# Half of a normalised convolution output transposed by DMA instead of TensorE, in a decoder layer on eight cores

### Which function is being tuned?

```python
def parallel_conv_mixer(h, w_mix_in, conv_a_w, conv_b_w, conv_b_b, ln_b_g, ln_b_b, w_mix_out):
    u = jnp.einsum("bsd,dc->bsc", h, w_mix_in)                      # D 1024 -> 2560
    b_a, c_a, v_a, glu_v, glu_g = jnp.split(u, [512, 1024, 1536, 2048], axis=-1)
    y_a = b_a * causal_dwconv(c_a * v_a, conv_a_w)                  # 3 taps, 512 channels
    z = glu_v * jax.nn.sigmoid(glu_g)
    z = causal_dwconv(z, conv_b_w) + conv_b_b                       # 31 taps, 512 channels
    y_b = jax.nn.silu(layernorm(z, ln_b_g, ln_b_b))
    y = jnp.concatenate([y_a, y_b], axis=-1)                        # (B, S, 1024)
    return jnp.einsum("bsc,cd->bsd", y, w_mix_out)

def reference(...):
    x = x + rmsnorm(parallel_conv_mixer(rmsnorm(x, mix_pre_g), ...), mix_post_g)
    x = x + rmsnorm(memory_cross_attention(rmsnorm(x, xa_pre_g), mem_n, ...), xa_post_g)
    x = x + rmsnorm(swiglu_ffn(rmsnorm(x, ffn_pre_g), ...), ffn_post_g)    # hidden 2816
    return x
```

### What does the change do?

The first half (h = 0, blocks 0 to 7) is no longer transposed on TensorE. SyncE issues one transposing DMA for each of its 8 blocks, as soon as VectorE has normalised it, from `zc` to `yb`; ScalarE then applies the silu in place in `yb`. The second half stays on TensorE, one unit behind each of the first four `b_unit`s. ScalarE now writes `cat` of unit 4 before any silu, and the eight silus come in another order around `cat` of unit 5.

```diff
         TO = [("x", n) for n in XT[:-2]] + [("x", n) for n in XT[-2:]]
-        TO += [("n", 0, c) for c in range(4)] + [("n", 1, c) for c in range(4)]
+        TO += [("n", 1, c) for c in range(4)]
...
+        YBI = order([(1, 0), (1, 1), (0, 0), (0, 1), (0, 2), (0, 3), (1, 2), (1, 3)])
...
             def n_t(h, c):
...
-                t8(("n", h, c), block, 128, (a_yb, 4 * h + c + 1)).then_inc(p_nt, 1)
+                t8(("n", h, c), block, 128, (a_yb, YBI[(1, c)])).then_inc(p_nt, 1)
...
             def outproj(b):
...
-                    q.wait_ge(a_yb, 4 * (b // 8) + c + 1)
+                    q.wait_ge(a_yb, YBI[(b // 8, c)])
...
             for u in range(4):
-                n_t(u // 2, 2 * (u % 2))
-                n_t(u // 2, 2 * (u % 2) + 1)
                 b_unit(u)
+                n_t(1, u)
...
             def yb_ev(h, c):
-                q.wait_ge(p_nt, 4 * h + c + 1)
-                e.activation(out=yb[:, c, h * 1024:(h + 1) * 1024], in_=tbv(TBANK[("n", h, c)]), func=AF.Silu,
+                out = yb[:, c, h * 1024:(h + 1) * 1024]
+                if h:
+                    q.wait_ge(p_nt, c + 1)
+                else:
+                    q.wait_ge(s_tr[5], 16 + 16 * P // 2)
+                e.activation(out=out, in_=tbv(TBANK[("n", h, c)]) if h else out, func=AF.Silu,
                              scale=sm[:, SM_LNG + c:SM_LNG + c + 1],
                              bias=sm[:, SM_LNB + c:SM_LNB + c + 1]).then_inc(a_yb, 1)
...
             kv_ev(1, 0)
             kv_ev(1, 1)
-            for c in range(4):
-                yb_ev(0, c)
             conv_a(4)
             yb_ev(1, 0)
             yb_ev(1, 1)
+            yb_ev(0, 0)
+            yb_ev(0, 1)
             conv_a(5)
+            yb_ev(0, 2)
+            yb_ev(0, 3)
             yb_ev(1, 2)
             yb_ev(1, 3)
...
             edge(3)
-            q.wait_ge(p_nt, 8)
+            q.wait_ge(p_nt, 4)
+            q.wait_ge(s_tr[5], 16 + 16 * P // 2)
             for j in range(3, 7):
                 load_gu(j)
...
+            for r in range(P // 2):
+                q.wait_ge(d_ln, r + 1)
+                e.dma_start_transpose(out=yb[:, :, r * 128:(r + 1) * 128], in_=zc[:, r, :]).then_inc(s_tr[5], 16)
             q.wait_ge(d_ya, 7)
```

### What does the profiler show before the change?

How to read it: one execution, slowest core, us unless ns; L and a number is a source line. 1 busy time by engine, 2 the same in 40 slices (tenths; PEclk the granted TensorE clock), 3 DMA queues, 4 the chain that set the end, 5 groups by cost and what they waited for, 6 DMA issues and landing times.

```text
span 862.2 us, 13027 instructions; the slowest of 8 cores (859.4 to 862.2 us)
## 1 busy us (share of the span) xinstructions
PE 836.6 (97%) x4548; PEld 411.8 (48%) x4548; DVE 389.0 (45%) x563; ACT 278.3 (32%) x611; POOL 128.7 (15%) x263
## 2 busy tenths in 40 slices
PE   4999999999899999999999999999999999999996
PEld 2655576655444444444444444444444444444442
DVE  3556349565668887775412242322223313221122
ACT  3455312272555665543212122221122211111111
POOL 5233002011223322232100020000000000000000
PEclk9899999999999999999999999999999999999999
DMA  8987549966951444439999344220342102300011
GB/s 194 278 154 145 99 80 162 171 115 147 237 118 50 122 125 121 120 101 196 195 201 170 71 145 125 73 38 1 110 122 63 48 1 86 121 2 0 1 49 74
DMA packets 55506, 95.48 MB, mean 111 GB/s; under 512 B 36721, under 2 KB 36721, under 8 KB 54290
## 3 DMA queue, kind: packets, MB, share of 16 engines
q0 software_dynamic: 7632, 36.54, 25.5%
q1 hardware_dynamic: 47810, 58.11, 23.5%
HBM read 103.38 MB, written 16.78 MB: 139 GB/s over the span
## 4 chain that ended last, share of the span: by engine, by line
PE 90%; issue 3%; ACT 3%; DVE 3%; DMA 1%; POOL 1%; DVEq 0%; ACTq 0%; POOLq 0%
PE pp L423 87%; PE pp L433 2%; DMA xa<-x 1%; DVE xc L1083 1%; ACT jk L879 1%; ACT jk L886 1%; DVE hs L1083 0%; ACT pb L929 0%; ACT pbe L929 0%; DVE tm L1086 0%; ACT jk L911 0%; DVE pT L1233 0%; ACT jk L802 0%; DVE pbe L1225 0%; DVE xd L1083 0%
## 5 line engine op out<-in xcount | busy, mean ns | idle before, releaser
L423 PE MATMUL pp<-h3a,wgu 128*128 128x512 bf16 x704 | 152.9, 379 | 0.0
L423 PE MATMUL pp<-h3b,wgu 128*128 128x512 bf16 x704 | 152.3, 379 | 0.0
L1086 DVE TENSOR_TENSOR actb<-pp,sg 128x512 bf16<-128x512 f32 x83 | 57.4, 692 | 198.9 <-PE pp L423 198.9
L944 ACT ACTIVATE sg<-pp 128x512 f32<-128x512 f32 x83 | 49.6, 597 | 215.6 <-PE pp L423 215.6
L1086 DVE TENSOR_TENSOR tm<-pp,G 128x512 f32<-128x512 f32 x96 | 64.5, 689 | 113.0 <-PE pp L423 104.1
L423 PE MATMUL pp<-wda,actb 128*128 128x512 bf16 x512 | 113.1, 379 | 0.0
L879 ACT ACTIVATE jk<-pp 128x512 bf16<-128x512 f32 x96 | 57.5, 599 | 169.2 <-PE pp L423 151.8
L423 PEld LDWEIGHTS pp<-h3b,wgu 128*128 128x128 bf16 x704 | 68.8, 98 | 83.1 <-issue 0.3
L423 PEld LDWEIGHTS pp<-h3a,wgu 128*128 128x128 bf16 x704 | 68.9, 98 | 82.8
L423 PEld LDWEIGHTS pp<-wda,actb 128*128 128x128 bf16 x512 | 50.1, 98 | 60.4
L1420 POOL TENSOR_SCALAR st<-st 128x1 f32<-128x1 f32 x48 | 19.5, 407 | 331.6 <-ACT jk L879 331.5
(11 more groups left out here) (132 smaller groups left out, 820.5 us busy)
## 6 DMA issues: line engine op xcount, KB each, us to landing
xd<-x SPq DMA_DIRECT2D x28, 512.0 KB, 7.0
wgu<-w_gu POOLq DMA_DIRECT2D x22, 512.0 KB, 16.4
xc<-x SPq DMA_DIRECT2D x16, 512.0 KB, 5.6
x<-xc SPq DMA_DIRECT2D x16, 512.0 KB, 5.6
out<-xd SPq DMA_DIRECT2D x16, 512.0 KB, 3.0
wda<-w_dn POOLq DMA_DIRECT2D x4, 1024.0 KB, 30.1
xa<-x SPq DMA_DIRECT2D x6, 512.0 KB, 7.5
xb<-x SPq DMA_DIRECT2D x5, 512.0 KB, 6.4
```

Source lines behind the costliest of these rows:

```text
L423: return e.matmul(out, lhsT=lhsT, rhs=rhs, start=k == 0, stop=k == n - 1)
L944: e.activation(out=sg[:, j % 2, :], in_=pp[PAIR[("gu", t, j)]][:, 0:512], func=AF.Silu).then_inc(a_sg, 1)
L1086: return e.tensor_tensor(out=out, in0=in0, in1=in1, op=op)
```

### How long did it take before?

| | |
|---|---|
| time, median of 3 executions | 863.49 us (863.44 the lowest) |
| the profiled execution's own time | 863.83 us |
| its span, slowest core | 862.2 us |
| TensorE matmul busy | 836.6 us (97%) |
| VectorE busy | 389.0 us (45%) |
| ScalarE busy | 278.3 us (32%) |
| chain that ended last | TensorE 90%, issue 3%, ScalarE 3%, VectorE 3%, DMA 1% |
| TensorE, DMA share and rate at 172 to 186 us | busy all 14.00 us, 0.68, 125 GB/s |

### What was predicted before the run?

TensorE was taken to bound the kernel from 150 us to outproj. ScalarE's new order was to turn 1.8 us won into 0.6 us lost: 863.5 + 0.6 = 864.1 us, range 861.7 to 865.4.

### What happened to the run time?

The kernel now needs 1.1% more time.

The changed kernel takes 873.19 us (872.99 to 873.21), the kernel before 863.51 us: ratio 1.0112, 95% interval 1.0099 to 1.0125. It is 9.7 us slower; 864.1 us was forecast, and the range ended at 865.4 us.

The account below looks back on a forecast made before the run.

Parts of the forecast that it names:

- Where the change acts, and the saved transposes: On TensorE, from 150 us to outproj without idle time: two groups of sixteen transposes go, 1.8 us saved, 861.7 us.
- Over 30 us until their silus, so I count nothing: Eight transposing DMAs, issued from 145 us, have over 30 us until their silus on ScalarE: counted as no cost.
- ScalarE's new order: On ScalarE, cat of unit 4 first makes later copies late; unit 5 starts 0.6 us later: 0.6 lost, not 1.8 won.
- The strongest way to the other side: ScalarE keeps up better than counted, cat of unit 6 comes in time, most of the 1.8 us stays: 861.9 us.
- The slow side that I did name: An end slower than the range would need the transposes to hold back the output projection's weights.

### Why was the prediction wrong?

**Where the change acts, and the saved transposes: right.** TensorE does bound the kernel there, and two turns of 0.90 us went away: the first unit behind the transposes began at 186.63 us instead of 188.81, 1.8 us earlier after allowing for a 0.4 us shift of the whole core.

**"Over 30 us until their silus, so I count nothing" for the eight transposing DMAs: wrong, and the main cause.** They were issued from 145 us and the silus stood ready at 180.3, but the last landed at 189.3. ScalarE waited 9.1 us for it with `cat`, the short convolution's result that the next product needs, behind the silus in its order, VectorE waited behind ScalarE, and TensorE stood 8.3 us and then ran the next 16 matmuls partly at the 1.2 GHz level (granted clock 0.50 at 196 to 199 us), in 5.05 us to the next unit's start instead of 3.45. Two runs enclose this cause. With the transposing DMAs taken out, so that the first half stays untransposed, the kernel took 865.3 us instead of 873.2: their late landing costs 7.9 us. With the transposes left just as late, but ScalarE's silus of that half moved behind the copies that TensorE needs, it took 863.2 us, the time of the kernel before (ratio 0.9996, 0.9987 to 1.0006). So the loss needs both the late landing and the place in ScalarE's order. The second run gains 2.1 us more than the first, because its order also moves silus and a table load out of the way of those copies.

**Why they landed late.** The prediction looked at the slack alone, over 30 us, and not at what the DMA engines had queued. In the kernel before they were fully busy in that stretch (columns: stretch, length, busy time and count of TensorE, weight load, VectorE, ScalarE and GpSimd, then granted clock, DMA share, GB/s):

```profile
150.00:170.00 20.00, 20.00 (x123) 11.79 (x121) 13.28 (x21) 5.59 (x7) 0.40 (x1) 1.00 1.00 171
```

The engines shared by packets and not by bytes. Weights that GpSimd had queued went in packets of some 16 KB, each transpose in 34 packets of 0.24 KB per engine, and the trace counts 51 against 51, 50 against 50, 69 against 69 in stretches of 5 us from 150 us on. A transpose so got 2% of the engines, and the first landed 39 us after its issue, just when the last weight had. One transpose alone took 38.5 us too. With the weights in packets of 2 KB the first landed in 12.3 us; with two of the weight loads put behind, the last landed near 166 us and the kernel took 865.7 us. The Trainium skill states this sharing in "DMA: Bandwidth & Descriptors", section "Queues, rings and completion order": each engine goes round the queues that have work, a whole packet at a time. The trace agrees from 150 us on, where the counts are equal; in the first 4 us after the first issue the transposes moved no packet against 61 of the weights.

**ScalarE's new order: the mechanism right, its size short by 1.7 us.** The forecast had VectorE's part of `cat` for unit 6 come 1.0 us late and unit 5 of the gate's projection (16 matmuls) start 0.6 us late, a net loss of 0.6 us (864.1 us) even with free transposes. Without the transposing DMAs those were 0.9 and 0.5 us. But the forecast had no term for the clock behind the stall: after 1.9 us of waiting, unit 5 took 5.13 us instead of 3.45, with a granted clock of 0.50 at 196 to 199 us. So the new order costs more than the saved transposes bring: the kernel without the transposing DMAs took 865.3 us, 0.19% more than the one before (0.10 to 0.29%).

**The strongest way to the other side did not come.** It was that ScalarE keeps up and most of the 1.8 us stays, 861.9 us; even without the transposing DMAs the kernel took 865.3 us. The slow side that I did name, transposes holding back the output projection's weights, did not come either: those weights landed 52.1 us after their issue, 51.4 before. It was the weights that held back the transposes, and I had looked at the contention in one direction only.

### What carries over to other kernels?

Before moving work to a DMA, look at what is queued on the DMA engines in the stretch and in which packets. Here a transfer of many tiny packets beside one of large packets advanced one packet for each large one, so its landing was set by the other's backlog and not by its own bytes. If it can't be issued in a quiet stretch, put its consumer behind everything that the bounding engine waits for in that in-order engine's program; here an order of that kind gave back 10 us, 7.9 of them the price of the late landing. And when TensorE bounds the kernel, count a stall of it with the slow matmuls that may stand behind it: 1.7 us behind one of 1.9 us here.

### What did the runs show of the hardware that was not expected?

- SyncE itself was held: the issue of the third transpose took 31.4 us while two were outstanding, where the issues of the convolution's transposes in the kernel before took 1.3 us by the median and 2.6 us at most. Anything behind it in SyncE's program would have waited too.
- Without the transposing DMAs a wait of TensorE of 1.9 us was followed by a granted clock of 0.50 at 196 to 199 us; with the silus of the transposed half put last a wait of 0.38 us was not, the clock stayed at 1.00. The length of one wait does not decide it: with one transposing DMA in place of eight TensorE waited 2.63 us and the clock stayed at 1.00 until 196 us; it fell (0.51 at 199 to 202 us) only after two more waits, of 0.48 and 1.94 us.
- Between the first issue of the transposes and their first packet lay over 4 us in each kernel traced at this point: no packet from 145 to 149 us in the changed kernel, and none before 149 us with the weights in 2 KB packets.
- In place in SBUF a silu of 1024 columns took 1.22 us, from PSUM 1.19 us.
